# A second level of the seven-product scheme in the five turned blocks of a projection

### What is the reference?

```
def mix_in(x, g_pre, w_in):
    return split_proj(rmsnorm(x, g_pre) @ w_in)      # (1024 + 32) x 2048 @ 2048 x (16 blocks of 512 and a few columns)

pp = mix_in(x_p, g_pre, w_in)
a_p, pC, pn, pm = mlstm_branch(pp, b_gates, g_head, C0, n0, m0, x_p.dtype)
b_p, pk, pv, pki = dsa_prompt(pp, x_p.dtype)
c_p = mem_branch(pp, pmk, pmv, x_p.dtype)
y_p = mix_out(x_p, a_p, b_p, c_p, w_out, g_post)
```

### Which lines change?

The five turned blocks become `deep`: each of their seven products is itself made by seven products of half the size in each direction (4 chunks of 128, 256 columns), 49 in all in place of 56 of that size. The weight operands of the inner products (`deep_t3`, `deep_t2`, `deep_t41`) are made by VectorE in each phase, one phase ahead. The row operands depend on the rows alone: GpSimd makes them once, for all seven phases, and stores them in memory (`ext`); each phase loads three of them (512 KB each; `deep_s2`, `deep_s1`, `deep_s4`), from ScalarE's queue, and one stays in place of a quarter of the rows (put back in the last deep block). Seven inner products gather in five banks, which ScalarE and VectorE read and add. The order of the blocks is changed so that the five come together, as blocks 9 to 13, beside the rotary and the dots with gathered keys, whose slots move; rotary works on half a tile at a time, and its stores move from GpSimd's queue to ScalarE's.

```diff
-    ORDER = [(C_SQ, ACT.Copy), (C_SK, ACT.Copy), (C_MQ, ACT.Copy), (C_SV, ACT.Copy), (C_Q, ACT.Copy), (C_Q + 512, ACT.Copy),
-             (C_K, ACT.Copy), (C_K + 512, ACT.Copy), (C_V, ACT.Copy), (C_V + 512, ACT.Copy), (C_SZ, ACT.Silu),
-             (C_MZ, ACT.Silu), (C_Z, ACT.Silu), (C_Z + 512, ACT.Silu), (C_O, ACT.Sigmoid), (C_O + 512, ACT.Sigmoid)]
+    ORDER = [(C_SQ, ACT.Copy), (C_SK, ACT.Copy), (C_SV, ACT.Copy), (C_V, ACT.Copy), (C_V + 512, ACT.Copy),
+             (C_SZ, ACT.Silu), (C_MZ, ACT.Silu), (C_Z, ACT.Silu), (C_Z + 512, ACT.Silu),
+             (C_MQ, ACT.Copy), (C_Q, ACT.Copy), (C_Q + 512, ACT.Copy), (C_K, ACT.Copy), (C_K + 512, ACT.Copy),
+             (C_O, ACT.Sigmoid), (C_O + 512, ACT.Sigmoid)]
     TURNED = [C_MQ, C_Q, C_Q + 512, C_K, C_K + 512]
+    DEEP = (9, 10, 11, 12, 13)
     N = len(ORDER)
+    STEPS = {0: ("u2", "u3", "21", "22", "12"),
+             5: ("u2", "11", "a11", "u3", "21", "22", "12", "a", "+")}
     def __init__(self):
         ring = [0, 2, 3]
@@ -776,6 +780,32 @@
     def turned(self, n):
         return self.column(n) in self.TURNED
+    def deep(self, n):
+        return n in self.DEEP
+    def deep_phase(self, n, phase):
+        return 7 * self.DEEP.index(n) + phase
+    def steps(self, phase):
+        return self.STEPS.get(phase, ("u2", "11", "u3", "21", "22", "12", "+"))
...
+        a_of = [a11, a12, rows_b, a21, a22, rows_a, rows_d]
+        w_of = ["11", "21", "11", "X", "21", "12", "22"]
+        sub = lambda x, i, j, n: x[:, 4 * i:4 * i + 4, n * j:n * j + n]
+        part_a, part_b, part_c = part2, part3, qout
+        target = [part_a, part_c, part_b, part_b, part_c, part_c, part_b]
+        DEEP_BANK = {"1": 0, "6": 1, "7": 2, "4": 7, "5": 3}
+        deep_at = lambda name: bank[DEEP_BANK[name]][:, 0:256]
...
+            def split_rows(phase):
+                sp.dma_start(sub(a_of[phase], 0, 1, 256), k.ext[phase, 0]).then_inc(x_split[phase], 16)
...
+                if n + 1 == fq.DEEP[0]:
+                    sp.wait_ge(ext_out, 16 * 5 * 7)
+                    sp.dma_start(deep_s2, k.ext[0, 1]).then_inc(s2_in, 16)
+                    sp.dma_start(deep_s1(n + 1, 0), k.ext[0, 2]).then_inc(s1_in, 16)
+                    for phase in range(3):
+                        split_rows(phase)
...
+            def deep(n):
+                if n == fq.DEEP[0]:
+                    sp.wait_ge(product, fq.products(n))
+                    split_rows(6)
+                store_quad_decode(n)
+                for t in range(4):
+                    store_quad(n, 0, t)
+                load_after(n, 0)
+                sp.wait_ge(w_sums, 4 * n + 4)
+                sp.wait_ge(product, fq.products(n, 3))
+                load_next(n, "11")
+                sp.wait_ge(product, fq.products(n, 4))
+                load_next(n, "X")
+                load_after(n, 1)
+                sp.wait_ge(product, fq.products(n, 5))
+                load_next(n, "21")
+                load_after(n, 2)
+                for t in range(4):
+                    store_quad(n, 1, t)
+                sp.wait_ge(product, fq.products(n, 6))
+                load_next(n, "12")
+                for kind in (2, 3):
+                    for t in range(4):
+                        store_quad(n, kind, t)
...
+            pool.wait_ge(sel_out, 16 * 10)
+            pool.wait_ge(x_sums, 10)
+            s3, s2, s4, s1 = (half_of(x) for x in (f2[:, 0:1024], f2[:, 1024:2048], deep_s2.rearrange("p c n -> p (c n)"),
+                                                   f1[:, 1024:2048]))
+            for phase, x in enumerate(a_of):
+                if phase:
+                    pool.wait_ge(ext_out, 16 * 5 * phase)
+                nc.gpsimd.tensor_tensor(s3, sub(x, 0, 0, 256), sub(x, 0, 1, 256), ALU.subtract).then_inc(s_made, 1)
+                nc.gpsimd.dma_start(k.ext[phase, 4], sub(x, 0, 1, 256)).then_inc(ext_out, 16)
+                pool.wait_ge(s_made, 4 * phase + 1)
+                nc.gpsimd.tensor_tensor(s2, sub(x, 1, 1, 256), s3, ALU.subtract).then_inc(s_made, 1)
+                nc.gpsimd.dma_start(k.ext[phase, 0], s3).then_inc(ext_out, 16)
+                pool.wait_ge(s_made, 4 * phase + 2)
+                nc.gpsimd.tensor_tensor(s1, s2, sub(x, 0, 0, 256), ALU.add).then_inc(s_made, 1)
+                nc.gpsimd.dma_start(k.ext[phase, 1], s2).then_inc(ext_out, 16)
+                nc.gpsimd.tensor_tensor(s4, sub(x, 1, 0, 256), s2, ALU.subtract).then_inc(s_made, 1)
+                pool.wait_ge(s_made, 4 * phase + 3)
+                nc.gpsimd.dma_start(k.ext[phase, 2], s1).then_inc(ext_out, 16)
+                pool.wait_ge(s_made, 4 * phase + 4)
+                nc.gpsimd.dma_start(k.ext[phase, 3], s4).then_inc(ext_out, 16)
...
+            def deep(n):
+                nonlocal at
...
+            def deep(n):
+                for phase in range(7):
+                    g, done, to = fq.deep_phase(n, phase), fq.products(n, phase), target[phase]
+                    after = (n, phase + 1) if phase < 6 else (n + 1, 0)
+                    turned_here = turned_before(n, phase)
+                    if turned_here == [QT]:
+                        keep_groups(QT)
+                    act.wait_ge(product, done + 1)
+                    if phase == 0 and g:
+                        act.wait_ge(deep_sum, fq.summed_by(n - 1, 6, "11"))
+                    if phase == 0 and g == 0:
+                        act.wait_ge(sums_read, 20 * fq.plain_before(n))
+                    if phase in (1, 2):
+                        act.wait_ge(quad_out[0], 64 * n)
+                    if phase == 3:
+                        act.wait_ge(deep_sum, fq.summed_by(n, 2, "u2"))
+                    if phase in (4, 5):
+                        act.wait_ge(quad_out[0], 64 * n + 16 * (phase - 3))
+                    if phase == 6:
+                        act.wait_ge(deep_sum, fq.summed_by(n, 5, "11"))
+                    nc.scalar.activation(to[:, 0, :], deep_at("1"), ACT.Copy).then_inc(u_kept, 1)
+                    if g:
+                        for j in range(2):
+                            act.dma_start(deep_s4[j], k.ext[phase, 3, :, 2 * j:2 * j + 2, :]).then_inc(s4_in, 16)
+                    if fq.deep(after[0]):
+                        act.wait_ge(product, done + 2)
+                        act.dma_start(deep_s2, k.ext[after[1], 1]).then_inc(s2_in, 16)
+                    if phase == 0:
+                        act.wait_ge(product, done + 3)
+                        act.wait_ge(deep_sum, fq.summed_by(n, 0, "u2"))
+                        nc.scalar.activation(to[:, 0, :], deep_at("1"), ACT.Copy).then_inc(eleven_kept, 1)
+                    act.wait_ge(product, done + 5)
+                    if g:
+                        before = (n, phase - 1) if phase else (n - 1, 6)
+                        act.wait_ge(deep_sum, fq.summed_by(*before, "22"))
+                    nc.scalar.activation(deep_five, deep_at("5"), ACT.Copy).then_inc(five_kept, 1)
+                    if phase == 0:
+                        act.wait_ge(decoded, n + 1)
+                        act.wait_ge(decode_out, 64 * n)
+                        nc.scalar.activation(pout_dec[:, :], bank[4][:, 0:P], fq.function(n)).then_inc(decode_read, 1)
+                    if fq.deep(after[0]):
+                        act.dma_start(deep_s1(*after), k.ext[after[1], 2]).then_inc(s1_in, 16)
+                    if n == fq.DEEP[-1]:
+                        act.dma_start(sub(a_of[phase], 0, 1, 256), k.ext[phase, 4]).then_inc(x_split[phase], 16)
+                    if turned_here and turned_here != [QT]:
+                        keep_groups(turned_here[0])
...
-                    rotate_products(nc.vector, rotary, r, qk[0:r, u], cs[0:r, u], rqk, ta, 2 * H, DH // 2)
-                else:
-                    rotate_sums(nc.vector, rotary, r, rqk, ta, DH // 2)
+                lo = H * what
+                rotate_products(nc.vector, rotary, r, qk[0:r, lo:lo + H], cs[0:r, u], rqk[:, lo:lo + H], ta, H, DH // 2)
+                rotate_sums(nc.vector, rotary, r, rqk[:, lo:lo + H], ta, DH // 2)
+                if what:
                     dve.sem_inc(sa_done, 1)
 
...
-                if rotated_in(n) and s >= 4 and (s - 4) % 8 < 2:
-                    rotate(rotated_in(n)[(s - 4) // 8], (s - 4) % 8)
-                if DOTS_IN <= n < DOTS_IN + 3 and s >= (12 if n == DOTS_IN else 4):
-                    i = s - 12 if n == DOTS_IN else 16 + 24 * (n - DOTS_IN - 1) + s - 4
-                    key_dots(i)
+                if rotated_in(n) and s < 24 and s % 8 < 2:
+                    rotate(rotated_in(n)[s // 8], s % 8)
+                if n == DOTS_IN and 16 <= s < 24:
+                    key_dots(s - 16)
+                if n == DOTS_IN + 1 and s < 24 and s % 2 == 0:
+                    key_dots(8 + s // 2)
+                if n == DOTS_IN + 2 and 2 <= s < 24:
+                    key_dots(20 + 2 * (s - 2))
+                    key_dots(21 + 2 * (s - 2))
 
...
```

(136 more changed lines are left out.)

170 lines of the change are left out of this document (130 added, 40 removed).

### What does the profiler show before the change?

One profiled execution on the slowest core, in us unless ns is written; L12 is line 12 of the kernel. 1 busy time (PEld: TensorE's weight loads), 2 busy tenths in 40 slices (PEclk: granted clock), 3 DMA queues, 4 the chain that ended last, 5 costly groups with the idle time before them and its releaser, 6 DMA issues.

```text
span 2770.9 us, 35015 instructions
## 1 busy us (share of the span) xinstructions
PE 2707.0 (98%) x13467; PEld 1838.3 (66%) x13467; DVE 1249.5 (45%) x2149; ACT 580.5 (21%) x1369; POOL 389.0 (14%) x794
## 2 busy tenths in 40 slices
PE   8998999999999999999999999999999999899998
PEld 6674468855854444488888888888755555455553
DVE  3242589767855744132222234453232333345553
ACT  3222459851000000000011100001232222222221
POOL 0000014320000000000000023330023300233331
PEclk9999999999999999999999999999999999999999
DMA  6557302212222312312332344553474411975652
GB/s 222 115 150 245 121 25 84 66 51 69 79 73 73 116 44 67 84 48 83 124 102 74 105 134 137 176 170 119 153 274 140 151 51 48 304 229 170 203 174 82
DMA packets 276801, 341.93 MB, mean 123 GB/s; under 512 B 40892, under 2 KB 229556, under 8 KB 271356
## 3 DMA queue, kind: packets, MB, share of 16 engines
q1 hardware_dynamic: 243036, 262.19, 30.4%
q0 software_dynamic: 16528, 67.92, 7.8%
q10 hardware_dynamic: 17072, 9.58, 1.2%
HBM read 262.16 MB, written 80.01 MB: 123 GB/s over the span
## 4 chain that ended last, share of the span: by engine, by line
PE 87%; DMA 2%; DVE 1%; issue 1%; SPq 0%; ACT 0%; POOL 0%; DVEq 0%; ACTq 0%
PE sbank L1494 38%; PE sbank L1491 17%; PE kept_bank L3298 8%; PE kept_bank L2258 6%; PE sbank L1374 2%; PE kept_bank L2285 1%; PE at_bank_dots L2235 1%; PE mo_bank_dots_num L3263 1%; PE mo_bank_kv L3274 1%; PE sbank L1259 1%; PE sbank L1337 1%; PE mo_bank_kv L3321 1%; PE at_bank_dec L2312 1%; PE sbank L1356 1%; PE at_bank_turn L2222 1%
## 5 line engine op out<-in xcount | busy, mean ns | idle before, releaser
L1494 PE MATMUL sbank<-w,xT 128*128 128x256 f32 x2688 | 588.1, 379 | 0.0
L1494 PEld LDWEIGHTS sbank<-w,xT 128*128 128x128 f32 x2688 | 508.8, 190 | 71.5 <-issue 2.9
L1974 DVE TENSOR_TENSOR pout_b<-pout_b,sbank 128x256 f32<-128x256 f32 x320 | 133.4, 421 | 501.1 <-PE sbank L1494 343.6
L1494 PE MATMUL sbank<-w,area 128*128 128x256 f32 x1408 | 305.9, 379 | 0.0
L1494 PEld LDWEIGHTS sbank<-w,area 128*128 128x128 f32 x1408 | 267.2, 190 | 36.2
L1937 DVE TENSOR_TENSOR w<-w 128x2048 f32<-128x2048 f32 x63 | 142.9, 2289 | 317.9 <-PE sbank L1494 205.5
L1491 PE MATMUL sbank<-xT,w 128*128 128x512 f32 x640 | 277.6, 593 | 0.0
L1589 ACT ACTIVATE pout_b<-sbank 128x256 f32<-128x256 f32 x120 | 44.3, 383 | 892.6 <-PE sbank L1494 466.0
L1491 PEld LDWEIGHTS sbank<-xT,w 128*128 128x128 f32 x640 | 121.2, 190 | 150.8 <-issue 150.7
L1494 PE MATMUL sbank<-w 128*128 128x256 f32 x704 | 155.6, 382 | 2.6 <-issue 2.6
L1494 PEld LDWEIGHTS sbank<-w 128*128 128x128 f32 x704 | 134.8, 192 | 21.3 <-issue 2.8
(11 more groups left out here) (482 smaller groups left out, 3505.6 us busy)
## 6 DMA issues: line engine op xcount, KB each, us to landing
w<-in_w_in SPq DMA_DIRECT2D x64, 1024.0 KB, 5.3
proj<-pout_b SPq DMA_DIRECT2D x176, 128.0 KB, 1.9
area<-in_x_prompt SPq DMA_DIRECT2D x16, 1024.0 KB, 7.3
attention_then_units<-proj SPq DMA_DIRECT2D x96, 128.0 KB, 3.8
area<-roped_q_of_decode POOLq DMA_DIRECT2D x32, 256.0 KB, 4.1
w<-in_w_out SPq DMA_DIRECT2D x4, 2048.0 KB, 16.5
y_of_groups_b_c<-out_parts SPq DMA_DIRECT2D x32, 256.0 KB, 2.3
mo_dec_states<-in_state_mlstm_C SPq DMA_DIRECT2D x32, 256.0 KB, 6.0
```

The costliest lines, as they stand in the source:

```text
L1494: last = nc.tensor.matmul(bank[t][:, 0:256], x(c, t * P, (t + 1) * P), at[name][:, c, :], start=first_ and c == 0, stop=c == 7, skip_group ...
L1974: nc.vector.tensor_tensor(out[:, t, :], x[:, t, :], product_at(n, t), ALU.add).then_inc(sums_read, 1)
```

### How fast was the old version?

| | |
|---|---|
| median of 3 runs | 2772.58 us (2769.94 to 2777.09) |
| the profiled execution, its span | 2772.72 us, 2770.9 us |
| PE busy | 2707.0 us, 98% |
| DVE, ACT, POOL busy | 1249.5 us (45%), 580.5 us (21%), 389.0 us (14%) |
| stretch 600 to 1050 us (four of the turned blocks and one other) | PE 450.00 of 450.00 us, DVE 287.41, ACT 40.11, POOL 19.60; clock 1.00; DMA share 0.24, 76 GB/s |
| stretch 1150 to 1400 us (other blocks, rotary at its end) | PE 250.00 of 250.00 us, DVE 75.89; DMA share 0.28, 83 GB/s |

### What did the forecast say?

TensorE was taken to bound the stage, busy for 450.00 of 450.00 us: 2772.6 us, less 57 us of shorter deep blocks, plus 12 us of new waits, gives 2728 us, range 2713 to 2756.

### Did it help?

Change in run time: +0.8%.

The changed kernel takes 2796.07 us (median of 4 runs, 2795.35 to 2796.97) against 2774.37 us for the kernel before in the same comparison: ratio 1.008, 95% interval 1.0062 to 1.0097. It is 22 us slower. The forecast was 2728 us, in 2713 to 2756.

The account below looks back on a forecast made before the run.

Parts of the forecast that it names:

- A deep block takes away 11.4 us of TensorE, 57 us in all: Five turned blocks: each falls from 97.2 us of 512-column matmuls to 85.8 us of 256-column ones, all on TensorE's path.
- VectorE does not take the lead: Deep blocks: VectorE needs about 6 us a phase against 12.3 us of TensorE; sums some 52 us a block, rotary or dots 15.
- The copy of phase 5 waits for a store behind a 1 MB load, which stops TensorE for 2 to 3 us in each block: Deep blocks, phase 5: ScalarE's copy waits for SyncE's store behind a load taking 5.3 us; TensorE stops 2 to 3 us.
- I charge 12 us: Sum charged for new waits: phase 5's copy, the start of the deep blocks and the key dots in block 14.
- The 44 key dots crowded into block 14: Block 14: dots with gathered keys crowded together, charged within the 12 us for new waits, without a size of their own.
- The strongest way to slower: Deep blocks: VectorE, ScalarE and row loads chain, each of 35 phases stalls 2 us or more, 2786 us; slower given 0.07.

### Why was the prediction wrong?

The forecast was 2728 us, 45 us faster; the kernel took 2796.07 us, 22 us slower than the kernel before. The main cause: the saving on TensorE was there, but it was given back in eleven stalls of TensorE, and in matmuls at half speed behind them. Each stall hangs on one small store that is issued late, twice right behind a 1 MB load, and on which an engine stands that TensorE needs. With two orders of issue mended and nothing else (the stores of roped keys back on GpSimd's queue; the stores of a deep block's fifth phase ahead of the loads on SyncE's), the kernel took 2739.44 us, a ratio of 0.9888 to the kernel before, where the change as made has 1.008.

- **A deep block takes away 11.4 us of TensorE, 57 us in all: right in the main.** From one decode product to the next, a turned block took 99.96 us before (778.66 to 878.62 us of the trace). With both orders mended, block 12, which has no rotary, took 90.06 us (1562.26 to 1652.32), 9.9 us less, 1.15 us of it still idle. With the dots of block 14 thinned out as well, the kernel took 2724.84 us against 2770.86 us before, 46 us less; TensorE's idle time in its deep blocks is another 7.7 us.
- **"VectorE does not take the lead": right as a sum, wrong as a conclusion.** It was busy for 59% of the deep blocks. But it works in one fixed order, and in blocks 9 to 11 the rotary of a tile stood ahead of the additions that free TensorE's banks. The rotary waits for the store of the tile before, and the change moved that store to the end of ScalarE's phase. VectorE waited up to 11.2 us at a time for it, 60.0 us in all, and TensorE behind it six times, 27.9 us. The prediction put this wait at nothing, without a reason: it is the step that failed. With these stores alone back on GpSimd's queue the six waits were gone, and the ratio was 0.998.
- **The copy of phase 5 waits for a store behind a 1 MB load, which stops TensorE for 2 to 3 us in each block: right that it waits, and nearly right in size; the reason holds for two blocks of five.** It was 15.9 us in five stalls, 3.2 us each. In blocks 12 and 13 the store was issued right behind the load; in blocks 9 to 11 it was issued late because SyncE first waited for the rotary. With the stores ahead of both loads, the first of them almost a phase earlier, the waits were gone, ratio 1.0015.
- **"I charge 12 us" for all new waits: wrong by a factor of seven.** Five blocks at 2 to 3 us use up these 12 us already, so that nothing was left for the start of the deep blocks and for block 14. The parts, from the traces: the idle time of TensorE in the deep blocks 46.3 us; the half-speed matmuls 20.3 us, taken as the busy time there (475.69 us) less that of the same matmuls with both orders mended (455.37); and block 14, 111.2 us from decode product to decode product (1804.72 to 1915.90) against 100.5 for a block of its kind before, 10.7 us. That is 77 us. From the first decode product to that of block 15 the trace says 1500.5 us before and 1527.1 after, 26.6 us more, where 57 less was forecast: 84 us to explain, of which these are 77.
- **The half speed wasn't in the sum.** The granted clock of 1460 to 1475 us, around two stalls, is 0.66, and the eight instructions of a product, which otherwise take 1.89 us, take up to 3.78:

```profile
1459.97 3.12 PE L1629 MATMUL sbank<-area,w 128*128 128x256 f32 x8 [4.48 <-DVE pout_b L2260]
...
1468.62 3.78 PE L1629 MATMUL sbank<-area,w 128*128 128x256 f32 x8 [3.28 <-ACT pout_b L1842]
```

Not each stall had this cost: behind the one of 1.05 us the eight took 1.99 us, and behind the six of 1.6 us in the run without row loads 1.97. The Trainium skill, in "TensorE: Matmul & The Clock Gate", section "HAM oscillation — how this bites in real kernels", says of a kernel whose engine waits again and again for its data that it starts cold each time, and puts the cost at half the throttled time; the trace agrees that stalls and the half clock come together, since with the stalls mended the deep blocks have 0.99.

- **"The 44 key dots crowded into block 14": named, and priced too low.** Two dots a step outrun the gathers: with both orders mended VectorE waited 23.1 us for gathered keys in that block, and it took 113.1 us; with 20 dots left out, 100.5 us.
- **The strongest way to slower, a chain of 35 phases that each stall by 2 us or more, 2786 us: the time came close to it by luck, the mechanism was another.** TensorE had eleven stalls of note in the 35 phases, each behind a store issued late; with both orders mended the deep blocks idle for 6.6 us of 462, at full row loads. With the row loads left out the eleven stalls stayed (21.0 and 9.5 us), so the 51 MB of loads aren't the cause either; they lengthened the waits, and the kernel without them had a ratio of 1.0005.

What a place behind a large load costs shows best without the row loads: there the query stores landed 1.8 us after their issue (median), as before the change, but the two copies that waited for a store issued 0.4 us behind a 1 MB load began 7.6 and 5.8 us after its issue; with the row loads these were 7.5 and 6.9. The Trainium skill, in "DMA: Bandwidth & Descriptors", section "Queues, rings and completion order", says that each DMA engine takes the descriptors of one ring in their order; the trace agrees as far as these two stores go, for the 1 MB load by itself takes 5.3 us, but gathers ran beside them. The medians of all key stores must not be read so: 6.2 us in the changed kernel, 5.5 with the order mended, 4.2 without the row loads. Most of their rise from 1.8 us isn't this order.

Some 7 of the 84 us are left unexplained by these terms, and the division of a stall between the wait and the half clock behind it was taken from traces of single executions.

### What carries over to other kernels?

When a change shortens the work between two hand-overs, list for every engine in the chain, in its program order, each wait that isn't part of the new work, and ask when its releaser is issued and what stands ahead of it in that queue: VectorE at 59% busy stopped TensorE for 27.9 us because of a store of 256 KB a tile, issued a few microseconds late. Issue stores that somebody waits for where they become ready, and ahead of large loads and of loads that must themselves wait. A stall can hide another: mending one of the two kinds here made the other grow, from 15.9 to 25.0 us. On a TensorE that was never idle, allow for matmuls at half speed behind the stalls: here 46.3 us of idle time came with 20.3 us of it.

### What did the runs show of the hardware?

- TensorE's granted clock was 1.00 through 450 us without a gap; with eleven stalls of 1 to 6 us in 522 us its mean was 0.95, and with two edits to the order of DMA issues it was 0.99.
- A 128 KB store of turned queries landed 1.8 us (median) after its issue in the kernel before and in the run without row loads, and 3.7 us beside the row loads. The copies that waited for a store issued right behind a 1 MB load began 7.6 and 5.8 us after its issue without the row loads, 7.5 and 6.9 with them.
- Heavy DMA traffic is borne where nobody waits for a late store: 240 GB/s and a DMA share of 0.74 in the deep blocks with both edits, with TensorE busy for 455.37 of 462 us.
